# A second home for raw gate and up weights, and late modulation summed along the free axis, in an eight-core hybrid decoder layer

## The diff under test

- Raw weights have two homes. Chunks 4, 6, 8, ... use the second; the load of chunk f + 2 is issued after the stores of hidden chunk f - 1, and chunk 3's load waits only for chunk 2's four differences and the splits of b11, b21 and b22.
- The four differences of chunk 2 are made by VectorE; GpSimd makes those of later chunks as before. Chunk 2's weights are rounded and split in the order b11, b21, b22, t2, t3, t1, t4, and the slots in which the blocks of chunks 0 and 1 lie are reassigned to fit.
- The late weights come host-packed with their outputs on partitions. silu(c) goes through DRAM and is spread over the partitions as a row; each of 56 steps multiplies 128 x 1024 elements and sums them along the free axis into one column (accum_out). The ring of weight rows has three places instead of two.
- The zeroing of rows on GpSimd, the bias row loads between the chunks, the matmuls with ones, the seven adding DMAs and the turning of rows into columns are gone. The gates go to DRAM in one small DMA, from which g1 is spread back over the partitions.

```diff
-SLOT = {(0, "b11"): "b11", (0, "b12"): "t2", (0, "b21"): "b21", (0, "b22"): "t4",
-        (1, "b11"): "t3", (1, "b12"): "t1", (1, "b21"): "b22", (1, "b22"): "extra"}
+SLOT = {(0, "b11"): "b11", (0, "b12"): "b21", (0, "b21"): "t3", (0, "b22"): "t1",
+        (1, "b11"): "b22", (1, "b12"): "t2", (1, "b21"): "t4", (1, "b22"): "extra"}
+FIRST = ("b11", "b21", "b22", "t2", "t3", "t1", "t4")
...
+def raw_place(f):
+
+    return int(f > 3 and f % 2 == 0)
...
-    def load_next(self, sp, f):
-
-        if f == 1:
+    def load(self, sp, f):
+
+        if f == 2:
             sp.wait_ge(self.first_split, len(PLAIN))
+        elif f == 3:
+            sp.wait_ge(self.t_made, 4)
+            for w in ("b11", "b21", "b22"):
+                sp.wait_ge(self.split, split_no(2, w))
+        elif f == 4:
+            self.blended(sp)
         else:
-            sp.wait_ge(self.t_made, 4 * (f - 1))
-            sp.wait_ge(self.split, split_all(f))
+            self.raw_free(sp, f - 2)
         for k in "gu":
-            self.load_one(sp, f + 1, k)
+            self.load_one(sp, f, k)
...
# SyncE
+        def send_gates():
+            sp.wait_ge(gates_made, 2)
+            sp.dma_start(gate_dram.rearrange("v (p c) -> p v c", p=P), gate_cols[:, :, :]).then_inc(gates_sent, 16)
+            sp.wait_ge(gates_sent, 16)
+            sp.dma_start(gate[:, :], gate_dram[0:1, :].to_broadcast([P, D])).then_inc(ffn.gate_in, 16)
...
         for f in range(1, FC):
-            if 1 < f < FC - 1:
-                ffn.load_next(sp, f)
             ffn.store_hidden(sp, f - 1)
-            if f <= LATE:
-                sp.wait_ge(zeroed, f)
-                sp.dma_start(part_late[0:1, f - 1, :], b_src[:, EARLY + f - 1, :]).then_inc(bias_in[f - 1], 16)
-        sp.wait_ge(weighed, count)
+            if f + 2 < FC:
+                ffn.load(sp, f + 2)
         for n in range(LAG):
             ffn.fill(sp, n)
+        send_gates()
...
# GpSimd
-        ffn.mix_weights(pool, 2)
         ffn.blended(pool)
-        pool.memset(part_late[:, 0, :], 0.0).then_inc(zeroed, 1)
-        bring(0)
+        pool.wait_ge(rows_sent, 16)
+        pool.dma_start(silu_row[:, :], silu_dram.to_broadcast([P, D])).then_inc(rows_in, 16)
+        pool.dma_start(late_bias[:, :, :], late_bias_cols.rearrange("p (v c) -> p v c", c=DC)).then_inc(bias_in, 16)
+        for n in range(ADA_RING):
+            bring(n)
...
# VectorE
-                dve.scalar_tensor_tensor(out=part_late[:, v, :], in0=ada[:, n % 2, :], scalar=silu_c[:, k:k + 1],
-                                         in1=part_late[:, v, :], op0=ALU.mult, op1=ALU.add).then_inc(weighed, 1)
+                w = ada[:, n % ADA_RING, :]
+                dve.scalar_tensor_tensor(out=w, in0=w, scalar=1.0, in1=silu_row[:, :], op0=ALU.mult, op1=ALU.mult,
+                                         accum_out=late_cols[:, v, k:k + 1]).then_inc(weighed, 1)
...
                 if n == len(steps) - 1:
                     ffn.split_weight(dve, 2, "b11")
+                    ffn.mix_weight(dve, 2, 1)
...
+                if n == len(steps) - 2:
+                    ffn.mix_weight(dve, 2, 0)
-        ffn.split_weight(dve, 2, "t2")
-        ffn.split_blend(dve, uf, "s3", KC - 1)
-        ffn.split_blend(dve, uf, "s2", KC - 1)
+        for w in FIRST[1:4]:
+            ffn.split_weight(dve, 2, w)
+        for name in ("s3", "s2"):
+            ffn.split_blend(dve, uf, name, KC - 1)
+        ffn.mix_weight(dve, 2, 2)
+        ffn.mix_weight(dve, 2, 3)
...
# TensorE
-                if f == FC - 1 and n == 1:
-                    pe.wait_ge(weighed, DC)
-                    pe.wait_ge(ffn.mixed, mixed_all(FC - 2))
-                    for e in range(2):
-                        last = pe.matmul(ffn.banks[:, 1 + e, :], ones[:, :], part_late[:, 0, e * HALF:(e + 1) * HALF], start=True,
-                                         stop=True)
-                    last.then_inc(gate_summed, 1)
```

More of the change, by code:

```diff
@@ L25 @@
 LATE = N_MOD - EARLY
-FOLDS = (64, 32, 16, 8, 4, 2, 1)
-GATES, COLUMNS = (3, 6), ((1, 2), (4, 5))
+GATES, SHIFTS, SCALES = slice(0, LATE, 3), slice(1, LATE, 3), slice(2, LATE, 3)
+N_GATES = len(range(0, LATE, 3))
+ADA_RING = 3
 ALPHA = 2.0 ** 0.25
@@ L390, in split_all, with split_no, raw_no @@
     return len(WEIGHTS) * (f - 1)
+def split_no(f, w):
+    return split_all(f - 1) + (FIRST if f == 2 else WEIGHTS).index(w) + 1
 def rounded_no(f, w):
-    return len(PLAIN) * f + PLAIN.index(w) + 1 if f < 2 else 2 * len(PLAIN) + split_all(f - 1) + WEIGHTS.index(w) + 1
+    return len(PLAIN) * f + PLAIN.index(w) + 1 if f < 2 else 2 * len(PLAIN) + split_no(f, w)
+def raw_place(f):
+    return int(f > 3 and f % 2 == 0)
+def raw_no(f):
+    return len([g for g in range(f + 1) if g != 1 and raw_place(g) == raw_place(f)])
 def made_all(f):
@@ L409, with __init__ @@
 class SplitFfn:
-    def __init__(self, nc, s, stage, w_gu, wd, h_dram, extra, plan):
+    def __init__(self, nc, s, stage, w_gu, wd, h_dram, extra, other_raw, plan):
         self.nc, self.h_dram, self.plan = nc, h_dram, plan
@@ L418, in __init__ @@
         self.banks = s.ps("banks", [P, 8, HALF])
-        self.raw = {k: s.sb(f"raw_{k}", [P, DC, P]) for k in "gu"}
+        self.raw = ({k: s.sb(f"raw_{k}", [P, DC, P]) for k in "gu"}, other_raw)
         with Scope(nc, stage + "A0") as a:
@@ L455, in __init__ @@
             self.a_hi["a21"], self.a_lo["a21"] = self.a_hi["s4"], self.a_lo["s4"]
-        self.raw_in = {k: s.sem(f"raw_in_{k}") for k in "gu"}
+        self.raw_in = [{k: s.sem(f"raw_in{m}_{k}") for k in "gu"} for m in range(2)]
         self.second_in, self.second_split = {k: s.sem(f"second_in_{k}") for k in "gu"}, s.sem("second_split")
@@ L499, in slot_free, with block_of @@
         return self.last_of(lambda g, what, n: g == f and (what[0], self.plan.steps[n][1]) == HALF_OF[w])
-    def block_of(self, weight, f=2):
+    def block_of(self, weight, f):
         if weight in HALF_OF:
@@ L506, in block_of @@
                 return self.temps[:, 2 * "gu".index(k) + d, :]
-            return self.raw[k][:, d * KC:(d + 1) * KC, :].rearrange("p c n -> p (c n)")
+            return self.raw[raw_place(f)][k][:, d * KC:(d + 1) * KC, :].rearrange("p c n -> p (c n)")
         return self.temps[:, int(weight[1]) - 1, :]
     def load_one(self, sp, f, k):
-        sp.dma_start(self.raw[k][:, :, :], self.src[f, :, "gu".index(k), :, :]).then_inc(self.raw_in[k], 16)
+        sp.dma_start(self.raw[raw_place(f)][k][:, :, :], self.src[f, :, "gu".index(k), :, :]).then_inc(self.raw_in[raw_place(f)][k], 16)
     def load_second(self, sp, k):
@@ L522, in raw_landed, with raw_free @@
         else:
-            eng.wait_ge(self.raw_in[k], 16 * max(f, 1))
-    def load_next(self, sp, f):
-        if f == 1:
+            eng.wait_ge(self.raw_in[raw_place(f)][k], 16 * raw_no(f))
+    def load(self, sp, f):
+        if f == 2:
             sp.wait_ge(self.first_split, len(PLAIN))
-        else:
-            sp.wait_ge(self.t_made, 4 * (f - 1))
-            sp.wait_ge(self.split, split_all(f))
+        elif f == 3:
[4 more added lines that the diff above has]
+            self.blended(sp)
+        else:
+            self.raw_free(sp, f - 2)
         for k in "gu":
-            self.load_one(sp, f + 1, k)
+            self.load_one(sp, f, k)
+    def raw_free(self, sp, f):
+        sp.wait_ge(self.t_made, 4 * (f - 1))
+        sp.wait_ge(self.split, split_all(f))
     def store_hidden(self, sp, f):
@@ L655, in product @@
         a, _, bank, joins = next(p for p in PRODUCTS if p[1] == w)
-        pe.wait_ge(self.split, split_all(f - 1) + WEIGHTS.index(w) + 1)
+        pe.wait_ge(self.split, split_no(f, w))
         if not joins and f < 4:
@@ L800, in fill @@
         if n < 2:
-            sp.wait_ge(self.t_made, 4 * (FC - 2))
-            sp.wait_ge(self.split, split_all(FC - 1))
+            self.raw_free(sp, FC - 1)
         elif slot_no(n) >= SLOTS:
@@ L1035, in down, with feed_forward_first @@
                 self.settle(dve, C22, i)
-def feed_forward_first(nc, c, packed_cols, w_early, w_ada, b_ada, x_t, x, rope_table, w_gu, wd, h_dram, ident, ones, table,
-                       silu_c, cols, part_late, x_sb, uf, ada, gate, h_raw, extra, s, shifts, scales, gate_dram, cols_dram):
+def feed_forward_first(nc, c, packed_cols, w_early, w_late, late_bias_cols, x_t, x, rope_table, w_gu, wd, h_dram, ident, ones, table,
+                       cols, silu_row, other_raw, ada, late_cols, late_bias, gate_cols, x_sb, uf, gate, h_raw, extra, s, shifts, scales,
+                       gate_dram, silu_dram):
     with Scope(nc, "ffn1_begin") as begin:
         begin.sb("over_last", [P, P])
-        c_col = begin.sb("c_col", [P, DC])
+        begin.sb("over_eps", [P, DC])
         early_sums, early_mods = (begin.sb(name, [P, DC, EARLY]) for name in ("sums", "mods"))
@@ L1047, in feed_forward_first @@
     s.sb("last_base", [P, 48])
[L1048 to L1051, removed]
```

(93 more changed lines are left out.)

20 lines of the change are left out of this document (7 added, 13 removed).

## What the kernel has to compute

```python
mod = silu(c) @ w_ada + b_ada                   # c: 1 x 1024, w_ada: 1024 x 9216
sh1, sc1, g1, sh2, sc2, g2, sh3, sc3, g3 = split(mod, 9)
u = x * (1.0 + sc1) + sh1                       # x: 1024 x 1024
x = layer_norm(ALPHA * x + 0.5 * (1.0 + g1) * swiglu(u, ffn1_wg, ffn1_wu, ffn1_wd), ln_g[0], ln_b[0])
u = x * (1.0 + sc2) + sh2
...                                             # mixer, gated by 1 + g2
u = x * (1.0 + sc3) + sh3                       # second SwiGLU, gated by 0.5 * (1 + g3)
```

## Baseline

| what | value |
|---|---|
| measured times, three runs | 1105.16, 1143.51, 1135.58 us (median 1135.58) |
| profiled execution, own time | 1105.52 us |
| its span | 1104.0 us (cores 1082.8 to 1104.0 us) |
| PE, DVE, ACT, POOL busy | 93%, 72%, 46%, 31% |
| PE share of the chain that ended last | 29%, the largest of any engine |
| granted TensorE clock, mean by core | 0.970 to 0.979 |
| the four 128x512 matmuls with ones for g1 (L1415) | 1.88 us |
| VectorE steps of the late modulation (L1290) | 56 of 1702 ns |
| PE waiting for mixes (L728) from 200 to 470 us | 2.8 us in 3 waits |

### One profiled run, no edit

One profiled execution on the slowest core, in us unless ns is written; L12 is line 12 of the kernel. 1 busy time (PEld: TensorE's weight loads), 2 busy tenths in 40 slices (PEclk: granted clock), 3 DMA queues, 4 the chain that ended last, 5 costly groups with the idle time before them and its releaser, 6 DMA issues. The chain is left out here.

```text
span 1104.0 us, 16789 instructions; the slowest of 8 cores (1082.8 to 1104.0 us)
## 1 busy us (share of the span) xinstructions
PE 1022.9 (93%) x4746; PEld 833.3 (75%) x4746; DVE 794.1 (72%) x1120; ACT 510.0 (46%) x886; POOL 342.9 (31%) x299
## 2 busy tenths in 40 slices
PE   4987899999999999989899899799999999979896
PEld 2766788888788888778788688699997557867685
DVE  4894677686777767667858778664735658889998
ACT  4562232232323223233456345553465546779694
POOL 0024475655556556310123010000000212524452
PEclk9998999999999999989999899899999999989899
DMA  8903545555454554477799962056231106399970
GB/s 256 324 20 96 182 137 162 169 156 188 150 168 141 164 180 153 152 217 235 215 293 272 262 184 60 16 144 225 83 115 54 40 1 229 119 321 296 326 255 20
DMA packets 91255, 187.10 MB, mean 169 GB/s; under 512 B 18563, under 2 KB 31251, under 8 KB 90140
## 3 DMA queue, kind: packets, MB, share of 16 engines
q1 hardware_dynamic: 78846, 147.78, 42.6%
q0 software_dynamic: 12320, 38.26, 12.3%
HBM read 168.34 MB, written 12.61 MB: 164 GB/s over the span
## 5 line engine op out<-in xcount | busy, mean ns | idle before, releaser
L677 PE MATMUL ffn_banks<-ffn1S_blends,ffn1A_t_hi 128*128 128x512 f32 x640 | 197.5, 390 | 0.0
L677 PE MATMUL ffn_banks<-ffn1S_blends,ffn1A_b_hi 128*128 128x512 f32 x480 | 152.0, 399 | 12.1 <-DVE ffn1A_u L728 12.0
L677 PEld LDWEIGHTS ffn_banks<-ffn1S_blends,ffn1A_t_hi 128*128 128x128 f32 x640 | 120.1, 188 | 25.5 <-issue 0.5
L1290 DVE SCALAR_TENSOR_TENSOR late_part_late<-ada_rows,far_silu_c,late_part_late 128x1024 f32<-128x1024 f32 x56 | 95.3, 1702 | 44.2 <-DMA ada_rows<-in_w_ada 44.2
L677 PE MATMUL ffn_banks<-ffn1S_blends,ffn1A_t_lo 128*128 128x512 f32 x320 | 124.5, 389 | 0.0
L677 PEld LDWEIGHTS ffn_banks<-ffn1S_blends,ffn1A_b_hi 128*128 128x128 f32 x480 | 91.7, 193 | 34.0 <-issue 14.8
L677 PE MATMUL ffn_banks<-ffn1S_blends,ffn1A_b_lo 128*128 128x512 f32 x240 | 95.0, 396 | 0.0
L568 ACT ACTIVATE ffn1A_t_hi<-ffn1A_t 128x512 fp32r<-128x512 f32 x80 | 48.3, 626 | 97.7 <-POOL ffn1A_t L555 84.3
L568 ACT ACTIVATE ffn1A_b_hi<-ffn_raw_g 128x512 fp32r<-128x512 f32 x40 | 25.1, 627 | 122.8 <-DMA ffn_raw_g<-in_ffn_gu 115.3
L585 DVE TENSOR_TENSOR ffn1A_t_lo<-ffn1A_t,ffn1A_t_hi 128x512 fp32r<-128x512 f32 x80 | 72.2, 925 | 8.8 <-ACT ffn1A_t_hi L568 8.8
L932 PE MATMUL ffn_banks<-ffn1B_d_hi 128*128 128x512 f32 x188 | 73.4, 390 | 3.7 <-ACT ffn1R_p L974 1.8
(11 more groups left out here) (464 smaller groups left out, 2598.8 us busy)
## 6 DMA issues: line engine op xcount, KB each, us to landing
ada_rows<-in_w_ada POOLq DMA_DIRECT2D x56, 512.0 KB, 4.8
ffn_raw_g<-in_ffn_gu SPq DMA_DIRECT2D x21, 512.0 KB, 6.6
ffn_raw_u<-in_ffn_gu SPq DMA_DIRECT2D x21, 512.0 KB, 7.6
ffn1E_early_room<-in_w_early SPq DMA_DIRECT2D x8, 1024.0 KB, 18.6
over_values_slot<-in_ffn_wg SPq DMA_DIRECT2D x3, 2048.0 KB, 11.4
hidden<-ffn1A_c SPq DMA_DIRECT2D x22, 256.0 KB, 8.5
hidden<-ffn1A_u SPq DMA_DIRECT2D x22, 256.0 KB, 6.4
ffn1R_pair<-hidden POOLq DMA_DIRECT2D x22, 256.0 KB, 7.8
```

What stands on the lines that cost most here:

```text
L677: last = pe.matmul(out, b[w][:, cols], u[a][:, c, :], start=(not joins and c == 0 and m == 0), stop=(c == KC - 1 and m == 2), skip_group_c ...
L1290: dve.scalar_tensor_tensor(out=part_late[:, v, :], in0=ada[:, n % 2, :], scalar=silu_c[:, k:k + 1], in1=part_late[:, v, :], op0=ALU.mult, ...
```

## Forecast, written ahead of the run

TensorE was taken as the bound, with gains only where it waits. The terms 9 + 2.5 + 1.9 + 1 - 1, about 14 us off the profiled 1105 us, gave 1091 us, range 1079 to 1103 us.

## On the chip

New time over old: 0.9885, so faster.

| | before | changed |
|---|---|---|
| median of all runs, us | 1121.2 (4 runs, 1105.16 to 1143.51) | 1101.61 (4 runs, 1090.86 to 1122.56) |
| profiled execution, us | 1105.52 | 1094.33 |
| span of the slowest core; of all cores, us | 1104.0; 1082.8 to 1104.0 | 1092.8; 1079.9 to 1092.8 |
| ratio to before | | 0.9885, 95% interval 0.9837 to 0.9933 |

Both medians contain runs in which the cores of one die had a lower granted clock; the ratio leaves them out, and is the number to go by. In a later set of runs the same two kernels gave 0.9888 (0.9846 to 0.9929). 1.15% of 1105 us is 12.7 us; the prediction's sum was about 14 us (its terms add up to 13.4), its time 1091 us.

What follows compares the result with a forecast made beforehand.

Steps and rivals of the forecast that it cites:

- What bounds the kernel: Whole kernel: TensorE is busy 93% of the span, 134 matmuls per 30 us undisturbed; gains come only where it waits.
- Chunk 3's stall: TensorE's 6.4 us wait at chunk 3: its raw load would go out at about 80 us, seven earlier, gaining 9 us.
- The rest of the products: Dropping the matmuls with ones saves 1.9 us; faster late sums and the earlier loads perhaps 1 us more.
- The differences on VectorE: Openings: chunk 2's four differences on VectorE end its slow 1.5 us operations, for a net gain of 2 to 3 us.
- Spreading g1 back: Start of the down projection: spreading g1 back competes with its first loads, perhaps 1 us lost.
- The end: End of the kernel: the adding DMAs there lie off the path, so their loss gains nothing.
- The slower way that was named: SyncE's single queue: new waits delay chunks 3 and 4 or the down projection's start beyond the old stall, about 1112 us.

## Looking back

### Why the prediction was wrong in its sum, though near in its total

Main cause, outright: the kernel got 12.7 us faster (ratio 0.9885) because chunk 3's raw load no longer waits in SyncE's queue behind a bias row (with that order alone changed in the kernel before, the products got 11.4 us and the kernel 9.8 us shorter), because VectorE no longer shares the openings with GpSimd (with the four differences put back on GpSimd, chunk 2 begins 4.0 us later), and because of a few smaller savings in the products; and it got no faster than that because the removal of one 32-byte tile moved the blends to 32 bytes past a multiple of 64, which took back 10.4 us in the products. With 32 unused bytes put in its place the same kernel reaches a ratio of 0.9832, 5.9 us less; its mean span is 9.8 us shorter.

- **What bounds the kernel.** The prediction took TensorE as the bound and looked for gains only where it waits. Right for the gains. But it took its pace in undisturbed stretches, 134 matmuls in 30 us, for a constant that the change can't touch. That is the step that failed: the sum has no term for a slower pace, and it cost 10.4 us in the products. After the change 130 matmuls fill the same 30 us at a full granted clock: 233.3 ns from one to the next, 226.8 before. With the 32 bytes put back the step is 226.8 ns again; the kernel before, with its right-hand tiles moved by the same 32 bytes, shows 233.3 ns.
- **Chunk 3's stall: 9 us forecast.** The mechanism was read rightly: load issued at 87.0 us, wait of 6.4 us, 54 matmuls in 20 us at a clock of 0.83. The term was too small. The order of SyncE's queue alone gave 11.4 us in the products: 7.9 us of waits over all chunks and about 3.5 us more, most of it slower steps after the waits. The chunks behind got their weights earlier as well (chunk 4's load went out at 99.6 us instead of 108.5, mean of the cores). In the changed kernel the load goes out at 77.5 us, earlier than the 80 us forecast.
- **The rest of the products: 1.9 us for the matmuls with ones and 1 us for earlier loads and faster sums forecast.** Without the address effect the products take 382.1 us, 4.8 less than with the new order alone. The traces divide the 4.8: the matmuls with ones take 1.3 us from start to start on every core (the 1.9 us was their busy time), 2.8 us are waits that the new order alone leaves and the changed kernel doesn't have, and 0.7 us is left over. Which part of the change ends those 2.8 us of waits, the second home or the new order of chunk 2's weights, was not separated. The late sums themselves did not get faster: the page has 56 of 1934 ns, where it had 56 of 1702.
- **The differences on VectorE: 2 to 3 us forecast, 3.2 us from trace to trace, 4.0 us when undone.** Chunk 2 begins by that much earlier. Right in mechanism, and a little too small: 128x512 operations of VectorE take 0.69 us where they took 1.50 us beside GpSimd's. The Trainium skill, "SBUF — State Buffer", section "SBUF: two separate sides", says that a VectorE operation with two SBUF inputs and a GpSimd operation that reads SBUF exclude each other on a shared pair of ports for a whole instruction. The traces agree: with the differences put back on GpSimd, a VectorE operation that began at 59.36 us, beside a GpSimd operation of 58.60 to 60.33 us, took until 60.88 us, 1.52 us instead of 0.69.
- **Spreading g1 back: 1 us lost forecast.** Nothing of it shows clearly. The down projection takes 231.9 us against 229.5, but 229.9 with the 32 bytes put back. So 2.0 of the 2.4 us go with the address.
- **The end: nothing forecast.** Not quite: where no core had the clock of 0.81, the last stage is 2.3 us shorter (388.3 against 390.6), although its work did not change. With the 32 bytes put back it takes 390.2 us again, and the kernel before, moved by 32 bytes, 388.1. There the 32 bytes help (see the last section).
- **The slower way that was named**, new waits in SyncE's queue for 1112 us, did not come about: the loads go out earlier than before. The loss came from where the prediction had not looked.

In the mean of the cores the gains were thus 16.2 us in the products and 3 to 4 us in the openings, against about 14 us in the whole forecast, and 10.4 us of them went to the address. That the forecast of 14 is near the measured 12.7 is luck: a gain set too low and a loss not seen nearly cancel. The predicted time was also counted from the one profiled execution of 1105 us. Against the median of all four runs of the kernel before, 1121.2 us, the predicted 1091 us would be a fall of 30 us, over twice what the ratio shows.

### What to carry to other kernels

Where a change adds or removes a tile, compare the addresses of the matmul operands before and after it, and compare the step from one matmul to the next in a stretch without waits: if it moved though the granted clock did not, pad before you judge the change. Here 32 bytes cost 10.4 us in one stage, and 6 to 10 us of the whole kernel, where the change gained 12.7. In a queue that issues its DMAs in order, as SyncE's did here, put a small load whose condition comes late behind the big load that the next stage needs: the 4 KB row here held up 1 MB of weights, and without that the products were 11.4 us shorter.

### What the runs showed of the hardware

**The step of a matmul depends on where the streamed operand and the weights lie: both at the same offset from a multiple of 64 bytes, or 32 bytes apart.** All matmuls here stream 512 columns of 4 bytes with a new stationary operand each. The table has the steps between 200 and 300 ns, from the start times, as means over all cores unless noted. "Padded" is the changed kernel with 32 unused bytes put where the tile was removed, "before moved" the kernel before with its right-hand tiles 32 bytes higher, and the second trace is another execution of the changed kernel, in which no core had the clock of 0.81.

| matmuls | streamed, stationary: bytes past a multiple of 64 | mean step, ns |
|---|---|---|
| products, before and padded | 0, 0 | 226.8 |
| products, changed, and before moved (cores at full clock) | 32, 0 | 233.3 |
| products, changed with only the blends padded | 0, 0 | 226.8 |
| last feed-forward up (lo weights streamed), before and padded | 0, 32 | 232.9 |
| the same, changed (second trace) | 32, 32 | 228.6 |
| down, changed (second trace): this and the next matmul from ring slots on the left | 0, 0 then 0, 0 | 227.7 |
| the same, both from slots on the right | 32, 32 then 32, 32 | 228.2 |
| the same, this one on the left, the next on the right | 0, 0 then 32, 32 | 235.3 |
| the same, this one on the right, the next on the left | 32, 32 then 0, 0 | 233.4 |

Neither place is bad in itself: 32 past a multiple costs little when both operands are there. The last stage of the kernel before had its weights (right side) and tokens (left side) at offsets 32 bytes apart; the change brought them together, which fits the 2.3 us that it gained.

The down projection takes both operands of a matmul from one ring slot, so a matmul's own two operands always agree. Yet in the changed kernel the step is 6 to 8 ns longer where the next matmul's slot lies at the other offset; in the kernel before, and padded, the same places show 226.7 to 227.2 ns. So the pair inside one matmul isn't what counts. What fits all rows is the streamed operand of one matmul against the weights of its neighbour in the stream. It may be the next one, whose weights are loaded while this one streams (on the page of the changed kernel weight loads are busy for 77% of the span beside the matmuls' 95%), but the rows can't tell the next from the one before. No run moved the weights alone, and other offsets than 0 and 32 bytes were not tried. The Trainium skill, "TensorE: Matmul & The Clock Gate", section "Back-to-back issue gap", says that in a stream of weight loads and matmuls the spacing is set by both together; that the place of one matmul's streamed operand and that of a neighbour's weights could act together fits this. Its figure of about 131 ns for 512 columns is not reached by these fp32 operands, whose step is 227 ns at best; the measurement decides.

**A granted clock of 0.81 comes and goes.** It showed in the last 100 us on cores 0, 1, 4 and 5 in one execution of the changed kernel and on none in another, and cost those cores about 6 us of their last stage (392 to 395 against 387 to 390 us). The Trainium skill, "TensorE: Matmul & The Clock Gate", section "Seeing it yourself", describes a peak-current limit at 13/16 that takes a whole die once a third core of it runs dense matmuls. The level agrees (0.8125); here, however, it showed on two cores of each die, in the records of the same execution in which the other two had full clock.
